# Attention scores of the heads with own keys: two passes over 128 rows and one shared pass over 64 rows in place of three passes over 96

## The chip, the cores and the metric

The kernel runs on one core of a Trainium2 chip. The metric is the time of one execution on the device, in microseconds (us). Five engines work side by side and meet at semaphores: TensorE (PE, with its weight loads as PEld), VectorE (DVE), ScalarE (ACT), GpSimd (POOL) and SyncE (SP, which here only issues DMAs). Transfers are issued from SP, ACT and POOL, each into a queue of its own.

## The reference, cut to what matters

The model has two layers. In each, 1280 tokens (256 of context, 1024 latent) go through attention with 16 heads in two groups and then through a mixture of experts. Eight heads (the MLA group) have their own keys: 64 numbers from a projection (nope) and 32 rotary numbers (rope) whose key side all eight heads share. The other eight (the GQA group) share two key heads of 64 numbers.

```python
q_mla = concatenate([q_nope, q_rope], -1)          # per head 64 + 32 = 96
k_mla = concatenate([k_nope, broadcast(k_rope)], -1)
s = einsum('bqhgd,bkhd->bhgqk', q, k) * scale
p = softmax(s, -1)
o = einsum('bhgqk,bkhd->bqhgd', p, v)
```

Context queries see the context keys alone (first layer only); latent queries see all 1280 keys.

## The kernel before, in words

The program runs layer by layer: `projections`, `attention`, `mix_and_route`, `routing`, `experts`. The change is in `attention` alone.

**Numbers in two parts.** Queries and keys lie in DRAM in two parts each, a high one (x = 0) and a low one (x = 1); a high part times a high part plus the two mixed products gives the score to nearly full precision. For an MLA head the contraction has 96 rows, so a score tile takes three passes over 96 rows (L1306 to L1317): K high by Q high, with a 97th row in which K holds ones and Q holds minus the row's maximum; K high by Q low; K low by Q high. `km` holds the keys of two pairs of heads, `q` the queries of five units.

**Units.** The work is cut into units (list U, L1022): a pair of heads by 4 tiles of 128 latent queries (`nq` = 512), 10 steps of 128 keys each; in the first layer a context unit of 2 steps follows every second pair. The pairs 0 to 3 are the MLA heads, so a layer has 8 latent MLA units; the first layer has two MLA context units as well. The pairs 4 to 7 are the GQA heads, whose score code (two passes) stays as it is.

**One step on TensorE**, in the order that the last loop of the PE block writes out by hand (L1369 to L1387): `scores(u, k)`, which is 6 matmuls of 512 columns for an MLA pair (two heads, three passes) into the two PSUM banks of `st`; at k = 6 `turn`, a transpose of the collected maxima; `begin` (L1279, at k = 0 to 5 for the next unit and at k = 8, 9 for the one after it), three matmuls into `sc` whose row maximum DVE takes (L1462); then at k = 0, 2, 5 and 8 `values` (L1344) for 2, 2, 3 and 3 steps, and at k = 1 `sums` (L1358). `values` puts one head on PSUM partitions 0 to 63 and the other on 64 to 127. ACT takes the exponential of `st` (L1403), DVE adds the results up (L1476). `begin` has one buffer: it waits until DVE has taken the maximum of the block before.

**The row of maxima.** After `turn`, ACT copies the 8 by 128 result to `nmT` (L1424) and `set_row` (L1182) spreads it by DMAs of 512 bytes, one per head and query tile, into row 96 of the next unit's queries. SP issues them, except half of those of unit 0, which ACT issues. `scores` of a unit's first step waits for them (`row_set`, L1294) ahead of its first matmul.

**What SP issues, in order.** At the start: unit 0's queries and pair 0's keys (the half of them that are nope rows; ACT issues the rope rows), then unit 1's high part, the row of unit 0, unit 1's low part, unit 2's queries, pair 1's keys, unit 3's queries. Then per unit: the queries of unit u + 4, after a change of pair the keys of the next pair, and at k = 6 the row of unit u + 1. POOL loads the values `va` once the first unit's low parts are there, and the GQA keys once the row of unit 0 is set. At the start ACT also writes the rows of ones (L1433, L1435).

Of the kernel before, what the change touches and what calls it, by code (L numbers as in the profile page):

```python
# [12 lines left out]
F32 = mybir.dt.float32  # L13
# [6 lines left out]
P = 128  # L20
# [983 lines left out]
def attention(nc, A, S, C, R, kept, layer):  # L1004
# [24 lines left out]
    AT = [sum(unit[3] for unit in U[:u]) for u in range(len(U) + 1)]  # L1029
    PT, QR, RC = 8, 5, 32  # L1030
    QB = P // 4
    SC = [(0, 512), (512, 1024), (1024, 1280)]
# [70 lines left out]
    with ExitStack() as cx:  # L1103
# [28 lines left out]
        ones_set, s_full, exp_done = sem("ones_set"), sem("s_full"), sem("exp_done")  # L1132
        a_full, max_done, nm_full, nm_out = sem("a_full"), sem("max_done"), sem("nm_full"), sem("nm_out")
        v_done, acc_done, op_taken = sem("v_done"), sem("acc_done"), sem("op_taken")
# [12 lines left out]
        def q_there(u, x):  # L1147

            return 16 * sum((2 if U[w][0] < G0 or x == 0 else 1) * (U[w][3] // NT or 2) for w in range(u % QR, u + 1, QR))

# [4 lines left out]
        def load_q(eng, u, x, part):  # L1155

            first_pair, t0, na, kb, nq = place(u)
            s, per = u % QR, 2 if kb == CT else 1
            tokens = slice(t0 * P, (t0 + na // per) * P)
            if first_pair >= G0 and x == 1 and part == 1:  # L1160
                return
            for j in range(per):
                pair, at = first_pair + j, slice(j * na // per, (j + 1) * na // per)
                if pair < G0 and part == 0:
                    src, dst = S["heads1"][:, x, pair, tokens], q[0:NOPE, s, x]
                elif pair < G0:
                    row = 2 * ROPE * (pair % 2)
                    src, dst = S["heads2"][row:row + 2 * ROPE, x, pair // 2, tokens], q[NOPE:QK, s, x]
                else:
                    src, dst = S["heads3"][:, part, pair - G0, tokens], q[part * HD:(part + 1) * HD, s, x]  # L1170
                eng.dma_start(dst[:, :, at, :].rearrange("p h a n -> p h (a n)").bitcast(F32),
                              src.rearrange("(h d) n -> d h n", h=2)).then_inc(q_loaded[s][x], 16)

        def load_k(eng, pair, x, part):

            if part == 0:
                src, dst = S["heads0"][:, x, pair, :].rearrange("(h d) n -> d h n", h=2), km[0:NOPE, pair % 2, x]
            else:
                src, dst = S["heads2"][0:ROPE, x, 3, :].unsqueeze(1).to_broadcast([ROPE, 2, NT * P]), km[NOPE:QK, pair % 2, x]
            eng.dma_start(dst.bitcast(F32), src).then_inc(k_loaded[pair % 2][x], 16)  # L1180

        def set_row(eng, v, heads):  # L1182
            pair, t0, na, kb, nq = place(v)
            at, x = (QK, 0) if pair < G0 else (HD, 1)
            eng.wait_ge(nm_out, T_NO[v] + 1)
            for h in heads:
                for a in range(na):
                    eng.dma_start(q[at:at + 1, v % QR, x, h, a, :].bitcast(F32),
                                  nmT[2 * a + h:2 * a + h + 1, T_NO[v] % 2, :].bitcast(F32)).then_inc(row_set[v % QR], 16)

        @block.sync
        def _(sp):
# [21 lines left out]
            load_q(sp, 2, 1, 0)  # L1214
            for x in range(2):
                for part in range(2):
                    load_q(sp, 3, x, part)
            for u in range(len(U)):
                pair = U[u][0]
                if u > 0:  # L1220
                    sp.wait_ge(s_full, AT[u])
                if u + 4 < len(U):
                    for x in range(2):
                        for part in range(2):
                            load_q(sp, u + 4, x, part)
                if pair >= G0 and U[u - 1][0] != pair:
                    part = slice((pair - G0) * KC // 4, (pair - G0 + 1) * KC // 4)
                    sp.dma_start(kept.front[:, :, :, :].rearrange("p a b n -> p (a b n)").rearrange("p (k n) -> p k n", k=KC)[:, part, :],
                                 A["w_o"][layer].rearrange("(a p) n -> p a n", p=P)[:, part, :]).then_inc(kept.w_loaded[pair - G0], 16)
                if pair and U[u - 1][0] != pair and pair + 1 < G0:  # L1230
                    for x in range(2):
                        for part in range(2):
# [14 lines left out]
        def _(pe):  # L1247
# [42 lines left out]
            def scores(u, k):  # L1290
                pair, t0, na, kb, nq = place(u)
                s, j = u % QR, AT[u] + k
                if k == 0:
                    pe.wait_ge(row_set[s], rows_set(u))  # L1294
                    pe.wait_ge(q_loaded[s][1], q_there(u, 1))
                    if pair < G0:
                        for p in (pair, pair + 1) if kb == CT else (pair,):
                            pe.wait_ge(k_loaded[p % 2][1], 32 * (p // 2 + 1))
                    else:
                        pe.wait_ge(g_loaded[1], 16)  # L1300
                if j >= 2:
# [3 lines left out]
                keys = slice(k * P, (k + 1) * P)  # L1305
                for h in range(2):  # L1306
                    for p, cols, tiles in ((pair, slice(0, nq), slice(0, na)),) if kb == NT or pair >= G0 else \
                            ((pair, slice(0, nq // 2), slice(0, na // 2)), (pair + 1, slice(nq // 2, nq), slice(na // 2, na))):
                        if pair < G0:
                            K = km[:, p % 2, :, h, keys]  # L1310
                            passes = [(K[0:QK + 1, 0], q[0:QK + 1, s, 0, h, tiles, :]), (K[0:QK, 0], q[0:QK, s, 1, h, tiles, :]),
                                      (K[0:QK, 1], q[0:QK, s, 0, h, tiles, :])]
                        else:
                            kv = (pair - G0) // 2
                            passes = [(kg[:, kv, keys], q[:, s, 0, h, tiles, :]), (kl[0:HD + 1, kv, keys], q[0:HD + 1, s, 1, h, tiles, :])]
                        for m, (kk, qq) in enumerate(passes):
                            ins = nc.tensor.matmul(st[:, j % 2, h, cols], kk, qq, start=(m == 0), stop=(m == len(passes) - 1))  # L1317
                ins.then_inc(s_full, 1)
# [75 lines left out]
        def _(act):  # L1394
# [32 lines left out]
            load_k(act, 0, 0, 1)  # L1427
            load_k(act, 0, 1, 1)
            load_q(act, 0, 1, 1)
            load_q(act, 1, 0, 1)  # L1430
            ones = C["ones"][:, 0:1]
            for s in range(2):
                nc.scalar.activation(km[QK:QK + 1, s, 0].rearrange("p h n -> p (h n)"),  # L1433
                                     ones[QK:QK + 1, :].to_broadcast([1, 2 * NT * P]), ACT.Copy).then_inc(ones_set, 1)
# [5 lines left out]
            for u, x in ((1, 1), (2, 0), (2, 1)):  # L1440
                load_q(act, u, x, 1)
            for u in range(len(U)):
# [66 lines left out]
        def _(pool):  # L1509
            pool.wait_ge(k_loaded[0][1], 32)  # L1510
            pool.wait_ge(q_loaded[0][1], q_there(0, 1))
# [1238 lines left out]
```

## Time and profile before

| | us |
|---|---|
| median of 3 runs | 3459.23 (3457.48 to 3462.58) |
| the profiled execution | 3460.31 |
| its span, first to last instruction | 3458.4 |
| TensorE busy | 3150.2 (91%) |
| VectorE busy | 2617.7 (76%) |
| ScalarE busy | 1777.9 (51%) |

How to read it: times are in us, durations of one instruction in ns where a row says "mean ns". A span is cut into instructions by engine; "idle before" is the time in which the engine did nothing ahead of an instruction, with what ended it. Matmuls are pipelined, so that two neighbours overlap in the rows and the distance between their starts is what one costs. The granted clock of TensorE is a share of 2.4 GHz: 1.00 or 0.50 of it. The attention of the first layer lies at 355 to 905 us of the span, its MLA part at 384 to 620 us; in the second layer the MLA part lies at 2094 to 2341 us.

### The profile page before, as it was taken

How to read it: one execution, taken by the hardware profiler on the slowest of the kernel's cores; microseconds unless marked ns; L12 is line 12 of the kernel's file. 1: busy time of each engine (PE TensorE's matmuls, PEld its weight loads, DVE VectorE, ACT ScalarE, POOL GpSimd, SP SyncE). 2: the span in 40 equal slices, each digit the busy share in tenths (PEclk: the TensorE clock that was granted, in tenths of full speed). 3: DMA queues.
4: the chain of work that ended last, by engine and by line, in shares of the span. 5: the costliest groups of instructions: out<-in, count | busy, mean ns of one | idle time of the engine just before them, and what ended most of it. 6: DMA issues, size and time to landing. Idle time of an engine off the chain costs nothing. (4 is left out here: it accounts for less than half of the span.)

```text
span 3458.4 us, 44535 instructions
## 1 busy us (share of the span) xinstructions
PE 3150.2 (91%) x14820; PEld 2254.5 (65%) x14820; DVE 2617.7 (76%) x2451; ACT 1777.9 (51%) x2048; POOL 1394.6 (40%) x1043
## 2 busy tenths in 40 slices
PE   6999699998895999999969979999989699999995
PEld 3776455544584888888847755554448488888882
DVE  3444566777687999999968857777868799999995
ACT  2333233343312888888844442334341388888883
POOL 2221011111212777777722210111111388888882
PEclk8999799999997999999989998999999799999997
DMA  7766723121545988879855556312134589799865
GB/s 293 261 243 209 190 76 73 56 69 52 196 147 199 367 310 353 312 292 385 338 189 171 162 157 157 77 43 71 41 113 181 218 301 380 297 364 353 327 257 215
DMA packets 288169, 734.59 MB, mean 212 GB/s; under 512 B 62440, under 2 KB 169360, under 8 KB 236712
## 3 DMA queue, kind: packets, MB, share of 16 engines
q0 software_dynamic: 109328, 502.86, 39.0%
q1 hardware_dynamic: 164344, 182.16, 17.2%
q10 hardware_dynamic: 14368, 47.99, 3.9%
q8 instruction: 63, 1.03, 0.1%
q14 instruction: 66, 0.54, 0.1%
HBM read 723.65 MB, written 124.37 MB: 245 GB/s over the span
## 5 line engine op out<-in xcount | busy, mean ns | idle before, releaser
L2414 DVE TENSOR_TENSOR ex_wl<-ex_back,ex_wh 128x2048 fp32r<-128x2048 f32 x288 | 652.2, 2291 | 94.5 <-ACT ex_wh L2328 94.5
L1403 ACT ACTIVATE at_pt<-at_st 128x1024 f32<-128x1024 f32 x328 | 335.3, 1024 | 545.0 <-PE at_st L1317 543.1
L2328 ACT ACTIVATE ex_wh<-ex_back 128x2048 fp32r<-128x2048 f32 x288 | 551.2, 1920 | 30.6 <-PE ex_vp L2259 17.2
L1462 DVE TENSOR_REDUCE at_nm<-at_sc 128x1 f32<-128x1280 f32 x246 | 365.5, 1486 | 198.5 <-PE at_sc L1279 195.3
L1476 DVE TENSOR_TENSOR at_acc<-at_acc,at_pt 128x1024 f32<-128x1024 f32 x256 | 322.7, 1260 | 99.7 <-ACT at_pt L1403 97.7
L2414 DVE TENSOR_TENSOR ex_wl<-ex_front,ex_wh 128x2048 fp32r<-128x2048 f32 x144 | 324.2, 2291 | 11.5 <-ACT ex_wh L2328 11.5
L2157 POOL DMA_INDIRECT ex_back<-in_w_down,piece_of x144 | 300.8, 2089 | 46.0 <-issue 43.4
L2328 ACT ACTIVATE ex_wh<-ex_front 128x2048 fp32r<-128x2048 f32 x144 | 275.2, 1922 | 84.5 <-SPq L2197 60.3
L1344 PE MATMUL at_op<-at_pt,at_va 128*64 128x512 f32 x1280 | 306.9, 609 | 0.2
L1317 PE MATMUL at_st<-at_q,at_km 96*128 96x512 f32 (+3 forms) x1008 | 265.6, 404 | 4.5 <-DVE at_nm L1462 4.0
L1317 PEld LDWEIGHTS at_st<-at_q,at_km 96*128 96x128 f32 (+1 forms) x1008 | 179.4, 192 | 98.0 <-issue 56.0
L2277 PE MATMUL ex_yp<-ex_wh,ex_hh 128*128 128x512 f32 x576 | 233.5, 405 | 1.8 <-ACT ex_hh L2332 1.8
L2257 PE MATMUL ex_vp<-ex_wh,ex_xh 128*128 128x512 f32 x576 | 231.7, 402 | 0.0
L2257 PE MATMUL ex_gp<-ex_wh,ex_xh 128*128 128x512 f32 x576 | 225.2, 391 | 5.1 <-DVE ex_xl L2405 4.7
L2278 PE MATMUL ex_yp<-ex_wl,ex_hh 128*128 128x512 f32 x576 | 228.1, 396 | 0.0
L2259 PE MATMUL ex_vp<-ex_wh,ex_xl 128*128 128x512 f32 x576 | 225.5, 391 | 0.0
L2259 PE MATMUL ex_gp<-ex_wh,ex_xl 128*128 128x512 f32 x576 | 225.2, 391 | 0.0
L2258 PE MATMUL ex_gp<-ex_wl,ex_xh 128*128 128x512 f32 x576 | 224.8, 390 | 0.0
L2258 PE MATMUL ex_vp<-ex_wl,ex_xh 128*128 128x512 f32 x576 | 224.4, 390 | 0.0
L2282 PE MATMUL ex_yp<-ex_wh,ex_hl 128*128 128x512 f32 x576 | 180.9, 396 | 0.0
L1344 PEld LDWEIGHTS at_op<-at_pt,at_va 128*64 128x64 f32 x1280 | 81.0, 137 | 146.3 <-issue 129.4
L874 PE MATMUL zp<-w_in,hP 128*128 128x480 f32 x360 | 158.9, 585 | 10.2 <-ACT hP L475 10.1
(320 smaller groups left out, 6692.3 us busy)
## 6 DMA issues: line engine op xcount, KB each, us to landing
ad_w<-in_w_ada POOLq DMA_DIRECT2D x48, 1024.0 KB, 9.9
heads<-T SPq DMA_DIRECT2D x80, 512.0 KB, 7.6
at_q<-heads SPq DMA_DIRECT2D x80, 256.0 KB, 4.2
at_km<-heads SPq DMA_DIRECT2D x16, 640.0 KB, 10.0
mr_ot<-o_s SPq DMA_DIRECT2D x18, 512.0 KB, 5.3
h_s<-mr_h ACTq DMA_DIRECT2D x18, 512.0 KB, 2.7
cy<-y_s POOLq DMA_DIRECT2D x9, 1024.0 KB, 7.4
at_rinv<-inv_s POOLq DMA_DIRECT2D x68, 128.0 KB, 2.9
```

Source lines behind the costliest of these rows:

```text
L1317: ins = nc.tensor.matmul(st[:, j % 2, h, cols], kk, qq, start=(m == 0), stop=(m == len(passes) - 1))
L1344: ins = nc.tensor.matmul(op[VD * h:VD * h + VD, 0:nq], va[:, k, col * VD:(col + 1) * VD], pt[:, j % PT, h, 0:nq], start=(k == 0), stop=(k ...
L1403: nc.scalar.activation(pt[:, j % PT, :, 0:nq], st[:, j % 2, :, 0:nq], ACT.Exp).then_inc(exp_done, 1)
L1462: nc.vector.tensor_reduce(nm[:, v % 3, s:s + 1], bank[:, 0:kb * P], AX.X, ALU.max, negate=True).then_inc(max_done, 1)
L1476: nc.vector.tensor_tensor(out, before, pt[:, j % PT, :, 0:nq], ALU.add).then_inc(acc_done, 1)
L2157: pool.indirect_dma_start(early.raw(u, p).rearrange("p a n -> p (a n)"), None, w, bass.IndirectOffsetOnAxis(R["wi"][:, p % 2, b:b + 1], 0) ...
L2257: nc.tensor.matmul(out[:, :], xh[:, k, :], wh[:, q, j, :], start=(k == 0), stop=False)
L2258: nc.tensor.matmul(out[:, :], xh[:, k, :], wl[:, q, j, :], start=False, stop=False)
L2259: ins = nc.tensor.matmul(out[:, :], xl[:, k, :], wh[:, q, j, :], start=False, stop=(k == KC - 1))
L2277: nc.tensor.matmul(out, hh[:, 2 * k + c, :], W[0][:, c, cols], start=(k == 0 and c == 0), stop=False)
L2328: nc.scalar.activation(wh[:, q], early.raw(u, p), ACT.Copy).then_inc(hi_done, 1)
L2414: nc.vector.tensor_tensor(wl[:, q], early.raw(u, p), wh[:, q].bitcast(F32), ALU.subtract).then_inc(lo_done, 1)
```

## The change

The 96 rows of one product leave 32 of the array's 128 rows unused. The three products have 288 rows together: the change lays them into 128 + 128 + 32. Pass one holds K high (96 rows) and the rope rows of K low, against Q high and Q high's rope rows again. Pass two holds K high and the lower half of K low's nope rows, against Q low and the lower half of Q high's nope rows. Left are the upper 32 nope rows of K low by Q high and the row of ones by maxima. They go into new tiles `kc` and `qc`, head 0 on partitions 0 to 32 and head 1 on 64 to 96, the rows between filled with zeros, as two matmuls of 64 rows, one on each half of the array. So a step has 4 matmuls over 128 rows and 2 over 64 in place of 6 over 96 or 97, all with 512 columns, and as many weight loads as before. The row of maxima goes to `qc`, and the wait for it stands behind the four matmuls over 128 rows.

Rows that stand twice are loaded twice: the low part of a pair's keys is 6 DMAs instead of 2 (960 KB more, by the shapes), that of a latent unit's queries also 6 instead of 2 (384 KB more). POOL clears the rows between with four memsets, for which ACT's rows of ones and SP's first `set_row` wait.

```diff
+    HALF, LOW, REST = P // 2, NOPE // 2, 6
...
+        kc = sb("kc", [P, 2, NT * P], F32R)
+        qc = sb("qc", [P, QR, 4, P], F32R)
...
@@ load_q
+                    if part == 0:
+                        src, dst = nope[x], q[0:NOPE, s, x]
+                    elif part == 1:
+                        src, dst = rope[x], q[NOPE:QK, s, x]
+                    elif part == 2:
+                        src, dst = rope[0], q[QK:P, s, 0]
+                    elif part == 3:
+                        src, dst = nope[0][0:LOW], q[QK:P, s, 1]
+                    else:
+                        h = part - 4
+                        eng.dma_start(qc[HALF * h:HALF * h + LOW, s, at, :].rearrange("p a n -> p (a n)").bitcast(F32),
+                                      nope[0][LOW:NOPE, h, :]).then_inc(q_loaded[s][x], 16)
+                        continue
...
@@ load_k
+            elif part == 2:
+                src, dst = rope[1], km[QK:P, pair % 2, 0]
+            elif part == 3:
+                src, dst = nope[1][0:LOW], km[QK:P, pair % 2, 1]
             else:
-                src, dst = S["heads2"][0:ROPE, x, 3, :].unsqueeze(1).to_broadcast([ROPE, 2, NT * P]), km[NOPE:QK, pair % 2, x]
+                h = part - 4
+                src, dst = nope[1][LOW:NOPE, h, :], kc[HALF * h:HALF * h + LOW, pair % 2, :]
...
@@ sync
-            load_k(sp, 0, 1, 0)
-            load_q(sp, 0, 1, 0)
+            for part in (0, 3, 4, 5):
+                load_k(sp, 0, 1, part)
+                load_q(sp, 0, 1, part)
             sp.wait_ge(R["tail_stored"], 48 * (layer + 1))
             load_q(sp, 1, 0, 0)
+            sp.wait_ge(last_clear, 2)
             for v in early:
                 set_row(sp, v, (0,))
-            load_q(sp, 1, 1, 0)
+            for part in (0, 3, 4, 5):
+                load_q(sp, 1, 1, part)
             load_q(sp, 2, 0, 0)
             for x in range(2):
-                for part in range(2):
+                for part in range(REST if x else 2):
                     load_k(sp, 1, x, part)
...
@@ tensor, scores
                 if k == 0:
-                    pe.wait_ge(row_set[s], rows_set(u))
                     pe.wait_ge(q_loaded[s][1], q_there(u, 1))
...
-                for h in range(2):
-                    for p, cols, tiles in ...
+                for p, cols, tiles in where:
+                    for h in range(2):
                         if pair < G0:
-                            K = km[:, p % 2, :, h, keys]
-                            passes = [(K[0:QK + 1, 0], q[0:QK + 1, s, 0, h, tiles, :]), (K[0:QK, 0], q[0:QK, s, 1, h, tiles, :]),
-                                      (K[0:QK, 1], q[0:QK, s, 0, h, tiles, :])]
+                            passes = [(km[:, p % 2, x, h, keys], q[:, s, x, h, tiles, :]) for x in range(2)]
...
+                    if pair < G0:
+                        if k == 0:
+                            pe.wait_ge(row_set[s], rows_set(u))
+                        for h in range(2):
+                            rows = slice(HALF * h, HALF * (h + 1))
+                            ins = nc.tensor.matmul(st[:, j % 2, h, cols], kc[rows, p % 2, keys], qc[rows, s, tiles, :], start=False, stop=True)
...
@@ scalar
+            act.wait_ge(last_clear, 2)
+            for h in range(2):
+                at = HALF * h + LOW
+                nc.scalar.activation(kc[at:at + 1, :, :].rearrange("p s n -> p (s n)"),
+                                     ones[at:at + 1, :].to_broadcast([1, 2 * NT * P]), ACT.Copy).then_inc(ones_set, 1)
...
@@ gpsimd
+            for h in range(2):
+                rows = slice(HALF * h + LOW, HALF * (h + 1))
+                nc.gpsimd.memset(kc[rows, :, :].rearrange("p s n -> p (s n)").bitcast(F32), 0.0)
+                nc.gpsimd.memset(qc[rows, :, :, :].rearrange("p s a n -> p (s a n)").bitcast(F32), 0.0).then_inc(last_clear, 1)
```

## Rows read from the trace of the kernel before

**Rows 1.** The page: the span, and DVE's two large groups of attention.
```profile
span 3458.4 us, 44535 instructions
...
L1462 DVE TENSOR_REDUCE at_nm<-at_sc 128x1 f32<-128x1280 f32 x246 | 365.5, 1486 | 198.5 <-PE at_sc L1279 195.3
L1476 DVE TENSOR_TENSOR at_acc<-at_acc,at_pt 128x1024 f32<-128x1024 f32 x256 | 322.7, 1260 | 99.7 <-ACT at_pt L1403 97.7
```

**Rows 2.** Stretch, length, busy PE, PEld, DVE, ACT, POOL; clock; DMA share; GB/s.
```profile
2094.00:2341.00 247.00, 241.54 (x1046) 142.42 (x1047) 177.59 (x141) 89.92 (x102) 29.76 (x45) 0.99 0.33 80
```

**Rows 3.** PE's timeline of one latent MLA unit, second layer: start, us, what.
```profile
2158.25 1.94 PE L1344 MATMUL at_op<-at_pt,at_va 128*64 128x512 f32 x8
2160.12 1.66 PE L1317 MATMUL at_st<-at_q,at_km 97*128 97x512 f32 x6
2161.61 0.75 PE L1279 MATMUL at_sc<-at_km,at_q 96*128 96x512 f32 x3
2162.29 0.64 PE L1358 MATMUL at_op<-at_acc,c_ones 128*32 128x256 f32 x8
...
2168.42 0.76 PE L1279 MATMUL at_sc<-at_km,at_q 96*128 96x512 f32 x3
2169.01 1.58 PE L1317 MATMUL at_st<-at_q,at_km 97*128 97x512 f32 x6
2170.76 0.86 PE L1279 MATMUL at_sc<-at_km,at_q 96*128 96x512 f32 x3 [0.17 <-DVE at_nm L1462]
...
2173.29 0.85 PE L1279 MATMUL at_sc<-at_km,at_q 96*128 96x512 f32 x3 [0.29 <-DVE at_nm L1462]
2174.07 2.80 PE L1344 MATMUL at_op<-at_pt,at_va 128*64 128x512 f32 x12
2176.80 1.66 PE L1317 MATMUL at_st<-at_q,at_km 97*128 97x512 f32 x6
...
2178.33 3.01 PE L1317 MATMUL at_st<-at_q,at_km 97*128 97x512 f32 x12
```

**Rows 4.** PE's timeline in the projections: another number format, same array shape.
```profile
1905.20 0.38 PE L882 MATMUL zp<-w_lo,hH 128*128 128x480 f32 x1
1905.42 0.38 PE L883 MATMUL zp<-w_hi,hL 128*128 128x480 f32 x1
1905.63 0.60 PE L925 MATMUL tp<-c_ident,k_tok 128*128 128x128 f32 x4
```

**Rows 5.** PE's waits at 2095 to 2345 us: total, times, longest.
```profile
PE at_sc L1279 <- DVE at_nm L1462: 5.6, 24, 0.7
```

**Rows 6.** Stretches at the start of attention, and DMA around them.
```profile
2065.00:2080.00 15.00, 4.22 (x10) 2.89 (x11) 3.17 (x3) 6.89 (x3) 0.00 (x0) 0.50 1.00 251
2080.00:2095.00 15.00, 10.59 (x25) 6.43 (x25) 11.28 (x8) 1.55 (x2) 2.28 (x4) 0.50 0.68 246
2095.00:2110.00 15.00, 14.67 (x56) 10.07 (x55) 9.71 (x8) 5.12 (x5) 0.56 (x1) 0.87 1.03 229
411.00:419.00 8.00, 6.64 (x30) 3.55 (x29) 4.61 (x5) 1.65 (x2) 0.00 (x0) 1.00 0.04 7
```

**Rows 7.** SP's timeline of DMA issues, second layer.
```profile
2096.20 12.07 SPq L1171 DMA_DIRECT2D at_q<-heads  x9
2117.43 4.98 SPq L1188 DMA_DIRECT2D at_q<-at_nmT  x8
```

**Rows 8.** PE's timeline where unit 1 begins, first and second layer.
```profile
418.75 1.58 PE L1317 MATMUL at_st<-at_q,at_km 97*128 97x512 f32 x6
...
2125.07 1.67 PE L1317 MATMUL at_st<-at_q,at_km 97*128 97x512 f32 x6 [0.49 <-DMA at_q<-at_nmT]
```

**Rows 9.** DMA issues at 2080 to 2082 us: KB each, us to landing.
```profile
at_va<-v_s POOLq DMA_DIRECT2D x1, 3200.0 KB, 11.4
```

**Rows 10.** POOL's groups by line: a memset.
```profile
L383 POOL MEMSET ad_row<- 128x3072 f32 x1 | 2.7, 2701 | 0.0
```

**Rows 11.** PE's timeline after a short idle time, first layer.
```profile
550.85 5.35 PE L1344 MATMUL at_op<-at_pt,at_va 128*64 128x512 f32 x12
```

More of the change, by code:

```diff
@@ L1147, in q_there @@
         def q_there(u, x):
-            return 16 * sum((2 if U[w][0] < G0 or x == 0 else 1) * (U[w][3] // NT or 2) for w in range(u % QR, u + 1, QR))
+            return 16 * sum(((REST if x else 2) if U[w][0] < G0 else 2 - x) * (U[w][3] // NT or 2) for w in range(u % QR, u + 1, QR))
         def stored(u):
@@ L1159, in load_q @@
             tokens = slice(t0 * P, (t0 + na // per) * P)
-            if first_pair >= G0 and x == 1 and part == 1:
+            if first_pair >= G0 and part > 1 - x:
                 return
@@ L1163, in load_q @@
                 pair, at = first_pair + j, slice(j * na // per, (j + 1) * na // per)
-                if pair < G0 and part == 0:
-                    src, dst = S["heads1"][:, x, pair, tokens], q[0:NOPE, s, x]
-                elif pair < G0:
+                if pair >= G0:
+                    src, dst = S["heads3"][:, part, pair - G0, tokens].rearrange("(h d) n -> d h n", h=2), q[part * HD:(part + 1) * HD, s, x]
+                else:
                     row = 2 * ROPE * (pair % 2)
-                    src, dst = S["heads2"][row:row + 2 * ROPE, x, pair // 2, tokens], q[NOPE:QK, s, x]
-                else:
-                    src, dst = S["heads3"][:, part, pair - G0, tokens], q[part * HD:(part + 1) * HD, s, x]
@@ L1171, in load_q @@
-                eng.dma_start(dst[:, :, at, :].rearrange("p h a n -> p h (a n)").bitcast(F32),
-                              src.rearrange("(h d) n -> d h n", h=2)).then_inc(q_loaded[s][x], 16)
+                    nope = [S["heads1"][:, y, pair, tokens].rearrange("(h d) n -> d h n", h=2) for y in range(2)]
+                    rope = [S["heads2"][row:row + 2 * ROPE, y, pair // 2, tokens].rearrange("(h d) n -> d h n", h=2) for y in range(2)]
+                    if part == 0:
[6 more added lines that the diff above has]
+                        src, dst = nope[0][0:LOW], q[QK:P, s, 1]
+                    else:
+                        h = part - 4
+                        eng.dma_start(qc[HALF * h:HALF * h + LOW, s, at, :].rearrange("p a n -> p (a n)").bitcast(F32),
+                                      nope[0][LOW:NOPE, h, :]).then_inc(q_loaded[s][x], 16)
+                        continue
@@ L1174, in load_k @@
+                eng.dma_start(dst[:, :, at, :].rearrange("p h a n -> p h (a n)").bitcast(F32), src).then_inc(q_loaded[s][x], 16)
         def load_k(eng, pair, x, part):
+            nope = [S["heads0"][:, y, pair, :].rearrange("(h d) n -> d h n", h=2) for y in range(2)]
+            rope = [S["heads2"][0:ROPE, y, 3, :].unsqueeze(1).to_broadcast([ROPE, 2, NT * P]) for y in range(2)]
             if part == 0:
-                src, dst = S["heads0"][:, x, pair, :].rearrange("(h d) n -> d h n", h=2), km[0:NOPE, pair % 2, x]
-            else:
-                src, dst = S["heads2"][0:ROPE, x, 3, :].unsqueeze(1).to_broadcast([ROPE, 2, NT * P]), km[NOPE:QK, pair % 2, x]
+                src, dst = nope[0], km[0:NOPE, pair % 2, x]
+            elif part == 1:
+                src, dst = rope[0], km[NOPE:QK, pair % 2, x]
+            elif part == 2:
+                src, dst = rope[1], km[QK:P, pair % 2, 0]
+            elif part == 3:
+                src, dst = nope[1][0:LOW], km[QK:P, pair % 2, 1]
+            else:
+                h = part - 4
+                src, dst = nope[1][LOW:NOPE, h, :], kc[HALF * h:HALF * h + LOW, pair % 2, :]
@@ L1183, in set_row @@
             pair, t0, na, kb, nq = place(v)
[L1184 removed]
             eng.wait_ge(nm_out, T_NO[v] + 1)
             for h in heads:
+                at = HALF * h + LOW
                 for a in range(na):
[L1188 removed]
+                    row = qc[at:at + 1, v % QR, a, :] if pair < G0 else q[HD:HD + 1, v % QR, 1, h, a, :]
+                    eng.dma_start(row.bitcast(F32),
                                   nmT[2 * a + h:2 * a + h + 1, T_NO[v] % 2, :].bitcast(F32)).then_inc(row_set[v % QR], 16)
@@ L1223, in _ @@
                     for x in range(2):
-                        for part in range(2):
+                        for part in range(REST if x else 2):
                             load_q(sp, u + 4, x, part)
@@ L1231, in _ @@
                     for x in range(2):
-                        for part in range(2):
+                        for part in range(REST if x else 2):
                             load_k(sp, pair + 1, x, part)
@@ L1316, in scores @@
                         for m, (kk, qq) in enumerate(passes):
-                            ins = nc.tensor.matmul(st[:, j % 2, h, cols], kk, qq, start=(m == 0), stop=(m == len(passes) - 1))
+                            ins = nc.tensor.matmul(st[:, j % 2, h, cols], kk, qq, start=(m == 0), stop=(m == 1 and pair >= G0))
+                    if pair < G0:
+                        if k == 0:
+                            pe.wait_ge(row_set[s], rows_set(u))
+                        for h in range(2):
+                            rows = slice(HALF * h, HALF * (h + 1))
+                            ins = nc.tensor.matmul(st[:, j % 2, h, cols], kc[rows, p % 2, keys], qc[rows, s, tiles, :], start=False, stop=True)
                 ins.then_inc(s_full, 1)
@@ L1427, in _ @@
             load_k(act, 0, 0, 1)
-            load_k(act, 0, 1, 1)
-            load_q(act, 0, 1, 1)
+            for part in (1, 2):
+                load_k(act, 0, 1, part)
+                load_q(act, 0, 1, part)
             load_q(act, 1, 0, 1)
             ones = C["ones"][:, 0:1]
-            for s in range(2):
-                nc.scalar.activation(km[QK:QK + 1, s, 0].rearrange("p h n -> p (h n)"),
-                                     ones[QK:QK + 1, :].to_broadcast([1, 2 * NT * P]), ACT.Copy).then_inc(ones_set, 1)
+            act.wait_ge(last_clear, 2)
+            for h in range(2):
+                at = HALF * h + LOW
+                nc.scalar.activation(kc[at:at + 1, :, :].rearrange("p s n -> p (s n)"),
+                                     ones[at:at + 1, :].to_broadcast([1, 2 * NT * P]), ACT.Copy).then_inc(ones_set, 1)
             nc.scalar.activation(kl[HD:HD + 1, :, :].rearrange("p h n -> p (h n)"),
@@ L1439, in _ @@
                 set_row(act, v, (1,))
-            for u, x in ((1, 1), (2, 0), (2, 1)):
-                load_q(act, u, x, 1)
+            for u, x, part in ((1, 1, 1), (1, 1, 2), (2, 0, 1), (2, 1, 1), (2, 1, 2)):
+                load_q(act, u, x, part)
             for u in range(len(U)):
```

14 lines of the change are left out of this document (8 added, 6 removed).

## The prediction

> **What bounds the kernel now.** I read the page first, for the span, then the stretches of the two MLA parts, then PE's timeline of one unit, then its waits, and last the DMA side of the start of attention. In the MLA part of the second layer TensorE is busy 241.5 of 247 us at full clock, VectorE 178, the DMA engines a third of the time [rows 2]; the first layer's looks the same. So PE sets the pace, and the reader is to see how little it idles: its waits for DVE's maxima are 24 of together 5.6 us [rows 5]. They lie where one `scores` alone stands between two `begin`s: from 2168.42 to 2170.76 is 2.34 us, from there to 2173.29 is 2.53 us, although `begin` and six matmuls are only 0.59 + 1.43 = 2.02 us of work [rows 3]. DVE needs 1.49 us for the maximum and 1.26 us for a sum [rows 1]. Per unit three steps are bound that way (k = 0, 4, 5); in the other seven, `values` or `sums` or a missing `begin` stands between, and PE's own time counts. With 8 latent MLA units a layer that is 16 x 7 = 112 steps where PE time is worth its full price.
>
> **The slot removed.** Twelve score matmuls last 3.01 us, six 1.58 us, so one costs 1.43 / 6 = 0.24 us [rows 3]. Whether it has 96 or 128 rows should not matter, since columns set the length: 128-row matmuls of 480 columns start 0.22 us apart [rows 4]. The step goes from six matmuls to four plus a pair. That a pair can share the array is seen in `values`, where the two heads lie on two halves of the columns: 12 matmuls take 2.80, 8 take 1.94, so 0.215 us each [rows 3], less than the 0.24 us of a score matmul, although there each number is worked in full precision and not in the short format. I take the pair of row halves to cost one slot: 0.24 us saved a step, 112 x 0.24 = 27 us, and 1 us for the four context steps, whose pieces are half as long and twice as many. Together -28 us. Weight loads stay six a step and hide under the matmuls.
>
> **The change of array shape.** The score matmuls fill the array; the new pair uses it as two halves. What such a change costs is in the rows of `values`: eight starts take 2158.25 to 2160.12 = 1.87 us where 8 x 0.215 is 1.72, so 0.15 us more; the `begin` ahead of a column-split group takes 0.68 us to the next start (2161.61 to 2162.29), ahead of scores 0.59 (2168.42 to 2169.01), 0.09 more; the scores behind a split group last 1.66 against 1.58, 0.08 more [rows 3]. In and out: 0.32 us. It isn't the number format, since passing from one format to another at the same array shape takes no longer than before (0.21 us from 1905.42 to 1905.63) [rows 4]. The new pair stands between scores and whatever comes next, mostly `begin` or scores over the full array, so it adds one way in and one way out in nearly every step. The trace has no row-split matmul. Its price lies between nothing (if only splitting columns costs) and 0.32 us plus a lost slot of 0.24 (if the halves' weight loads can't run ahead). I take 0.32, by the nearest row, the column split. Then a step is 0.24 shorter and 0.32 longer: +0.08 x 112 = +9 us, and about +1 for the context steps, together **+10 us**. The three DVE-bound steps take either without a trace: 2.02 + 0.08 stays under 2.34.
>
> The Trainium skill (TensorEngine Tiling (Array Packing), Key Properties) says that changing the tiling mode, unlike changing the tile, drains TensorE. It makes no difference between rows and columns, so by it the sum is the +10; if it held for columns alone, the sum would be -28. The trace agrees for columns.
>
> **The DMAs behind which the row of maxima stands.** This is the other large term. SP issues in order into one queue. Between the row of unit 0 and that of unit 1 it now issues 384 KB more for each of the units 1 to 4 and 960 KB more for pair 1's keys (a few of them on ACT's queue): 2496 KB, 2.56 MB. The DMA engines are full there, at 229 GB/s (share 1.03 at 2095 to 2110 us) [rows 6], so that is 11.2 us. Ahead of it 1344 KB more are loaded for unit 0 and pair 0, in a stretch that is full too, at 251 GB/s [rows 6]: 5.5 us, by which POOL's `va` load starts later. It takes 11.4 us [rows 9] and then runs into the next loads; a third of 2080 to 2095 us was free [rows 6], so I count 3 of the 5.5 us. Together the queue is 14.2 us longer when the row of unit 1 comes. SP's nine query issues from 2096.20 take 12.07 us, over 1 us each where eight row issues take 4.98 [rows 7], so its queue is full already. In the second layer PE even now waits 0.49 us for that row, until 2125.07 [rows 8]. It would land at 2139.3. The wait is moved behind four matmuls, so PE comes to it at 2125.07 - 0.49 + 0.96, or 0.6 later by the +0.08 of seven steps: 2126.1. **13 us idle.** In the first layer DMA is quiet from 411 us (share 0.04) [rows 6]; with 14.2 us and 1 us for the row itself it lands at 426.2, and PE is there at 418.75 [rows 8] + 0.96 + 0.6 = 420.3: **6 us**. After an idle time of that kind the clock is at half for a while: at 550.85 twelve `values` matmuls take 5.35 us in place of 2.80 [rows 3, 11]. I take 2.5 us for each layer, 5 in all. Bounds of this term: 0, if the additional rows find free room, and 30, if all 5.5 us count and clock losses double.
>
> **What is hidden.** POOL's four memsets have 2560 columns; 3072 take 2.70 us [rows 10], so they last some 9 us, to 2074 us, and then ACT's three rows of ones, 6.9 us in all [rows 6], end at 2081. They are needed after the first `turn`, ahead of SP's first row at 2089. If that cover were gone, they would cost what they are late. SP's additional first issues, eight instead of two at 0.63 us (4.98 / 8) [rows 7], end well ahead of it too. Later units: six or so more issues on SP are 4 us of a unit of 31 us, and the larger key loads (2.9 MB and 1.2 MB of queries, 18 us at 229 GB/s) end before the next row is due, and PE comes to the wait 0.96 us later than now. The first `begin` needs the first loads of both queues only, which keep their place.
>
> **Sum.** 3460.3 (the profiled execution; its span is 3458.4) + 10 + 19 + 5 = 3494.3. That execution is 1.1 us over the median, so 3493.
>
> **The rivals.**
> - *The shape change is free, the row stalls.* -28, but PE comes 1.7 us earlier to both waits, so they are 23 us and the clock 5: 0 in sum, 3460. For it: nothing here shows row splitting to cost. Against: the column split does, in each of its groups. Chance 0.22.
> - *The shape change is free and the row is not late* (the side of faster): the place is the same pair and the same wait, the price -28, and it decides once in and out cost under 0.24 us and the additional 2.56 MB move at well over 229 GB/s, or SP's queue lets the rows pass. 3431. Against: the existing wait of 0.49 us. Chance 0.10.
> - *The halves don't share* (the change doesn't do what it says): the two matmuls run one behind the other and nothing drains: no slot saved, and about 25 us of stalls and clock, 3484. Chance 0.06.
> - *They drain and don't share*: 0.32 x 112 = 36, 4 for context, 24 of stalls: 3523. Chance 0.04.
> - *Forecast*: 0.58.
>
> **How the numbers follow.** About 0.2% (7 us) is what a measurement of this kernel can tell from no change. Faster: the second rival and a part of the first where the stalls are short: 0.16. Within: the rest of the first but a little, 0.13. Slower: 0.71. The forecast's own range is 3475 to 3508 (stalls 5 less or 14 more). To leave out no more than 2 in 10, the range goes down to 3446, into the first rival with its stalls halved, and up to 3508.
>
> **What would show it.** Right: in a unit's timeline the start of a 64-row pair lies about 0.1 us late, the next `begin` or score later as well, and a step outside the DVE waits lasts 0.08 us longer; the pair's two starts lie a few ns apart. At the first step of unit 1 PE waits for the row DMAs, 13 us in the second layer and 6 in the first, with the DMA share near 1.0 all the while, and the half clock follows. Wrong: even spacing of 0.24 through the pair, waits for maxima that grow from 0.17 and 0.29 to 0.4 and 0.5 us (the saving turning into waits there), or a row that lands in time. The GQA units and all other stages should keep their lengths.

## The result, and the profile after

The changed kernel takes 3503.02 us (median of 4, 3497.94 to 3507.94) against 3459.39: ratio 1.0127, 95% interval 1.0112 to 1.0142: slower, by far more than the 0.2% that the prediction takes for measurable, and near the upper end of its range (3508). The profiled execution took 3497.94 us and is the fastest of the four; its span is 37.6 us longer than that of before. From the first `begin` to the last GQA score, the first layer's attention went from 533.0 to 553.7 us and the second's from 485.4 to 505.7: 41 us. The GQA part took 239.9 and 219.1 us and now takes 239.3 and 219.9, so the loss is in the MLA part: 21.4 us in the first layer and 19.5 in the second. In the profiled execution some 5 us came back behind the experts (from their last matmul to the next one of PE it is 13.6 us for 18.7), which isn't explained; the medians are 43.6 us apart.

The page after, to set beside [rows 1]: matmuls and weight loads are as many as before, PE is busy 24 us more, DVE as long as before.

```profile
span 3496.0 us, 44643 instructions
...
PE 3174.5 (91%) x14820; PEld 2216.7 (63%) x14820; DVE 2617.6 (75%) x2451; ACT 1779.3 (51%) x2048; POOL 1352.6 (39%) x1051
```

PE's timeline of a steady unit after, second layer; it answers to [rows 3]:

```profile
2202.59 1.94 PE L1378 MATMUL at_op<-at_pt,at_va 128*64 128x512 f32 x8
2204.46 1.20 PE L1345 MATMUL at_st<-at_q,at_km 128*128 128x512 f32 x4
2205.59 0.50 PE L1351 MATMUL at_st<-at_qc,at_kc 64*128 64x512 f32 x2
2206.02 0.86 PE L1308 MATMUL at_sc<-at_km,at_q 96*128 96x512 f32 x3
2206.72 1.10 PE L1345 MATMUL at_st<-at_q,at_km 128*128 128x512 f32 x4
2207.76 0.50 PE L1351 MATMUL at_st<-at_qc,at_kc 64*128 64x512 f32 x2
2208.47 0.85 PE L1308 MATMUL at_sc<-at_km,at_q 96*128 96x512 f32 x3 [0.21 <-DVE at_nm L1499]
```

Its two matmuls start 4 ns apart, and the pair lasts 0.50 us in all, as one matmul does, so it shares the array. But it costs 0.43 us to the next start, and it starts 1.04 us after the first of four full matmuls (2206.72 to 2207.76) that are worth 0.93; the `begin` behind it takes 0.70 to the next start where it took 0.59 between scores [rows 3]. The waits for DVE grew by 0.04 and 0.05 us only. From one such wait to the same one a unit later it is 2176.49 to 2208.47, 31.98 us; before it was 30.98, 2170.76 [rows 3] to this row:

```profile
2201.74 0.73 PE L1279 MATMUL at_sc<-at_km,at_q 96*128 96x512 f32 x2 [0.17 <-DVE at_nm L1462]
```

The start of attention in the second layer, PE's timeline where unit 1 begins; it answers to [rows 8, 11]:

```profile
2150.77 1.09 PE L1345 MATMUL at_st<-at_q,at_km 128*128 128x512 f32 x4
2159.13 0.80 PE L1351 MATMUL at_st<-at_qc,at_kc 64*128 64x512 f32 x2 [7.27 <-DMA at_qc<-at_nmT]
2159.86 1.44 PE L1308 MATMUL at_sc<-at_km,at_q 96*128 96x512 f32 x3
2161.22 3.68 PE L1378 MATMUL at_op<-at_pt,at_va 128*64 128x512 f32 x8
2164.84 1.73 PE L1345 MATMUL at_st<-at_q,at_km 128*128 128x512 f32 x4
```

The stretches around it (columns as in [rows 6]):

```profile
2119.00:2134.00 15.00, 13.67 (x48) 7.15 (x46) 7.88 (x6) 4.72 (x5) 1.79 (x3) 0.80 1.05 250
2134.00:2149.00 15.00, 14.45 (x62) 6.88 (x61) 11.53 (x10) 5.27 (x6) 0.00 (x0) 1.00 1.03 269
2149.00:2157.00 8.00, 2.86 (x13) 1.60 (x11) 2.62 (x2) 1.02 (x1) 0.00 (x0) 0.93 1.07 240
2157.00:2161.00 4.00, 1.87 (x5) 1.12 (x5) 0.00 (x0) 1.02 (x1) 0.00 (x0) 0.50 0.91 202
```

Four full matmuls of unit 1 go out, then PE idles 7.27 us for the row while the DMA engines are full (1.07), and what follows runs at a clock of 0.50: the pair 0.80 for 0.50, `begin` 1.44 for 0.84, `values` 3.68 for 1.94, the scores 1.73 for 1.20. From the pair to the next pair it is 7.36 us (to 2166.49) where a steady step has 4.2, so 3.2 us are lost. SP's timeline shows the queue; it answers to [rows 7]. Its last loads ahead of the row are issued until 2144.6, nearly a unit after the first, with stalls of several us in the rows x6 and x2, and the eight row DMAs stand behind them. Their issue is hardly late: it begins 2.8 us after `turn` (2141.91) where it was 1.4 before. But from the end of the issues to the end of the wait it is 9.5 us (2149.66 to 2159.13) where it was 2.7 (2122.41 to 2125.07 [rows 7, 8]); the row waits for the transfers ahead of it.

```profile
2125.57 10.42 SPq L1187 DMA_DIRECT2D at_q<-heads  x6
2136.03 3.73 SPq L1184 DMA_DIRECT2D at_qc<-heads  x2
2139.80 3.88 SPq L1187 DMA_DIRECT2D at_q<-heads  x6
2143.73 0.90 SPq L1184 DMA_DIRECT2D at_qc<-heads  x2
2144.67 4.99 SPq L1213 DMA_DIRECT2D at_qc<-at_nmT  x8
```

In the first layer PE waits 2.57 us at the same place, and the clock falls there too (the stretch is in the columns of [rows 6]):

```profile
427.27 0.50 PE L1351 MATMUL at_st<-at_qc,at_kc 64*128 64x512 f32 x2 [2.57 <-DMA at_qc<-at_nmT]
...
428.48 3.55 PE L1378 MATMUL at_op<-at_pt,at_va 128*64 128x512 f32 x8
...
430.00:433.00 3.00, 3.00 (x10) 0.95 (x6) 0.08 (x1) 0.60 (x1) 0.00 (x0) 0.65 0.00 1
```

`values` takes 3.55 us for 1.94, and the next pair starts 5.87 us after this one (at 433.14) for 4.2: 1.7 us are lost.

PE's waits (total, times, longest), second layer first, from 2110 to 2400 us, which takes in 15 us of the GQA part, then the first, 383 to 660. The row is awaited twice in each layer, at unit 1 (7.3 and 2.6 us) and already at unit 0 (1.1 and 1.5). The 3.7 us for DVE in the first layer are new.

```profile
PE at_st L1351 <- DMA at_qc<-at_nmT: 8.4, 2, 7.3
PE at_sc L1308 <- DVE at_nm L1499: 7.2, 25, 0.7
...
PE at_sc L1308 <- DVE at_nm L1499: 8.7, 19, 3.7
PE at_st L1351 <- DMA at_qc<-at_nmT: 4.1, 2, 2.6
```

These 3.7 us lie in the first step of the first layer's unit 4, the second of pair 1; the expectations of e3, e5 and e7 below call it unit 3. The timeline of all engines there, and the stretch behind it:

```profile
500.87 0.51 POOL L1567 DMA_DIRECT2D at_dc<-den_s  x1 [2.21 <-DMA den_s<-at_den]
502.64 0.34 DVE L1519 RECIPROCAL at_rc<-at_dc 32x32 f32<-32x32 f32 x1 [5.69 <-DMA at_dc<-den_s]
502.91 1.42 DVE L1499 TENSOR_REDUCE at_nm<-at_sc 128x1 f32<-128x1280 f32 x1
...
504.38 1.43 PE L1308 MATMUL at_sc<-at_km,at_q 96*128 96x512 f32 x3 [3.67 <-DVE at_nm L1499]
...
504.40:510.00 5.60, 5.60 (x13) 2.13 (x14) 2.55 (x2) 0.52 (x1) 2.30 (x3) 0.50 0.16 50
```

The divisors of a finished unit go out to DRAM and back in by small DMAs from POOL. They come late, DVE stands in order at their reciprocal for 5.69 us, and the maximum that `begin` awaits stands behind it. The half clock follows here too (0.50). From its first score to the next unit's, unit 4 lasts 38.3 us where its neighbour without a wait, unit 3, has 31.9.

### The profile page after: what moved, and what is told of

Read it like the earlier page. It is cut to its first block and busy times, and to the rows that moved or that the text cites. A ratio compares the mean times of both kernels' runs of the same rounds, so it can differ in the third digit from the quotient of the medians.

```text
span 3496.0 us, 44643 instructions
## 1 busy us (share of the span) xinstructions
PE 3174.5 (91%) x14820; PEld 2216.7 (63%) x14820; DVE 2617.6 (75%) x2451; ACT 1779.3 (51%) x2048; POOL 1352.6 (39%) x1051
## 5 line engine op out<-in xcount | busy, mean ns | idle before, releaser
L1378 PE MATMUL at_op<-at_pt,at_va 128*64 128x512 f32 x1280 | 313.1, 619 | 0.2
L2198 POOL DMA_INDIRECT ex_back<-in_w_down,piece_of x144 | 282.8, 1964 | 48.0 <-issue 43.4
L1345 PE MATMUL at_st<-at_q,at_km 128*128 128x512 f32 (+1 forms) x672 | 195.9, 414 | 4.0 <-DVE at_nm L1499 4.0
L2204 POOL DMA_INDIRECT y_s<-ex_y,row_to x72 | 170.4, 2367 | 35.0 <-issue 20.7
L1345 PEld LDWEIGHTS at_st<-at_q,at_km 128*128 128x128 f32 x672 | 115.5, 193 | 86.9 <-issue 61.9
```

What stands on the lines that cost most here:

```text
L1378: ins = nc.tensor.matmul(op[VD * h:VD * h + VD, 0:nq], va[:, k, col * VD:(col + 1) * VD], pt[:, j % PT, h, 0:nq], start=(k == 0), stop=(k ...
L2198: pool.indirect_dma_start(early.raw(u, p).rearrange("p a n -> p (a n)"), None, w, bass.IndirectOffsetOnAxis(R["wi"][:, p % 2, b:b + 1], 0) ...
```

## The experiments

All eight start from the changed kernel. Attention is compared by units and by its length (first layer, second layer), because the runs differ by up to 10 us elsewhere: from the first `begin` to the last GQA score, and, as the MLA part, to the first GQA score. The MLA part is the better measure: the GQA part, whose score code no run changes, lasts anything from 237.6 to 245.4 us in the first layer and from 218.1 to 224.3 in the second. Each length is read from one execution.

| kernel | unit, us | attention, us | MLA part, us | longest wait for the row, second layer | time, us (ratio to before) |
|---|---|---|---|---|---|
| before | 30.98 | 533.0, 485.4 | 293.0, 266.3 | 0.5 | 3459.4 |
| the change | 31.98 | 553.7, 505.7 | 314.4, 285.8 | 7.3 | 3503.0 (1.0127) |
| e1 row ahead of queries | 31.97 | 552.6, 497.7 | 313.1, 275.9 | 1.2 | 3495.0 (1.0102, 1.0085 to 1.0119) |
| e2 full array | 30.90 | 535.6, 501.1 | 297.6, 279.7 | 9.3 | 3500.5 (other experts) |
| e3 no additional loads | 31.97 | 541.7, 497.9 | 299.9, 276.4 | none | 3478.5 (1.0067, 1.0041 to 1.0093) |
| e4 pair late | 31.06 | 546.1, 501.1 | 305.6, 279.9 | 8.7 | 3482.6 (1.0061, 1.0044 to 1.0077) |
| e5 loads moved | 31.97 | 544.5, 494.4 | 303.5, 276.1 | 1.5 | 3484.0 (1.0077, 1.0052 to 1.0103) |
| e6 one half | 33.54 | 559.5, 517.7 | 314.3, 294.3 | 1.5 | 3546.7 (one execution, other experts) |
| e7 late and moved | 31.07 | 539.2, 487.7 | 298.1, 269.9 | 0.2 | 3469.5 (1.0034, 1.0019 to 1.0049) |
| e8 hybrid | 30.90 | 536.0, 491.0 | 298.7, 266.9 | 0.5 | 3464.0 (1.0004, 0.9992 to 1.0017; other experts) |

**The full array in place of two halves (e2).**

```diff
-                            rows = slice(HALF * h, HALF * (h + 1))
-                            ins = nc.tensor.matmul(..., kc[rows, p % 2, keys], qc[rows, s, tiles, :], ...)
+                            ins = nc.tensor.matmul(..., kc[:, p % 2, keys], qc[:, s, tiles, :], ...)
```

> The changed kernel with the two matmuls of the third pass over all 128 rows of the array instead of 64 each (each head's third product then also takes in the other head's rows; the exponential is of a tenth of the score so that it stays finite; loads, waits and number of instructions are the same). Theory (leaving and entering the full-array shape costs 0.3 to 0.4 us a step, sharing gives back 0.24): the steady unit of the second layer, 31.98 us now and 30.97 before the change, comes back to 30.9 to 31.0 us, about 1 us a unit, and the two matmuls start 0.23 us apart without the 0.1 us on either side. Rival (the step is longer because 128-row passes or the larger operands are slower): the unit stays near 32 us or grows by the slot that is no longer shared, to 33.6. Attention alone is to be compared, since other scores lead to other experts.

PE's timeline of e2:

```profile
2227.04 1.19 PE L1345 MATMUL at_st<-at_q,at_km 128*128 128x512 f32 x4
2228.07 0.63 PE L1350 MATMUL at_st<-at_qc,at_kc 128*128 128x512 f32 x2
2228.54 0.74 PE L1308 MATMUL at_sc<-at_km,at_q 96*128 96x512 f32 x3
2229.11 1.09 PE L1345 MATMUL at_st<-at_q,at_km 128*128 128x512 f32 x4
2230.04 0.63 PE L1350 MATMUL at_st<-at_qc,at_kc 128*128 128x512 f32 x2
```

Two matmuls one behind the other cost 0.47 us (2228.07 to 2228.54), 0.04 more than the shared pair's 0.43. What goes are 0.11 ahead (1.04 becomes 0.93, 2229.11 to 2230.04) and 0.13 behind (`begin` 0.57 for 0.70). The unit is back at 30.9. So 128 rows cost nothing against 96, and the whole +1.0 us a unit is the passage to another array shape and back. The row waits of the second layer stayed, 9.3 us at unit 1 and 1.5 at unit 0.

**Both on one half (e6).** `rows = slice(0, HALF)` for both heads.

> The changed kernel with both matmuls of the pair on rows 0 to 63, one half of the array (the second head then takes the first head's rows in its third product; the exponential is of a tenth of the score). They can't share any more. Theory (two halves share: their starts are 4 ns apart and the pair takes one slot): starts 0.22 to 0.24 us apart, and each of the seven steps that DVE doesn't bind is that much longer: units of 33.4 to 33.7 us where they are 31.98. Rival (the pair's time is the change of shape alone and the halves run one behind the other anyway): units stay at 31.98.

The pair, in PE's timeline of e6:

```profile
2222.28 1.20 PE L1345 MATMUL at_st<-at_q,at_km 128*128 128x512 f32 x4
2223.41 0.73 PE L1351 MATMUL at_st<-at_qc,at_kc 64*128 64x512 f32 x2
2224.07 0.84 PE L1308 MATMUL at_sc<-at_km,at_q 96*128 96x512 f32 x3
```

0.66 us from the pair's start to `begin` instead of 0.43: sharing is real and worth 0.23, and 33.54 us a unit, as expected. The short wait for the row in the table is no gain: the half clock lasts until 2161 us here, unit 0 of the second layer is 6.4 us longer than in the changed kernel (39.5 for 33.1), and PE comes to unit 1's row that much later.

**The pair behind `begin` (e4).**

```diff
                     scores(u, k)          # the four full matmuls
                     for v, s in ahead(u, k):
                         begin(v, s)
+                    shared(u, k)          # the pair; ahead of turn at k = 6
                     if k == 0 and u > 0:
```

> The changed kernel with the shared pair of latent units issued behind begin instead of ahead of it (except at k = 6, where turn follows). At k = 0, 1, 2, 5 and 8 the pair then stands right ahead of values or sums, which split the array too, so one return to the full array falls away in each. Theory (each change of array shape has its price, about 0.17 us): five times 0.17 us a unit less, so units of 31.1 to 31.3 us where they are 31.98, together 11 to 14 us, about 3490; the row is also awaited 0.7 us later. Rival (the price belongs to a passage from row halves to column halves as much as to one by the full array, and the first matmul of each shape pays it): only 0.1 us is saved at each, units of 31.5. Rival (the exponential, 0.7 us later, holds up values): units stay at 32 or grow.

PE's timeline of e4, k = 0 and 1:

```profile
2215.79 0.85 PE L1308 MATMUL at_sc<-at_km,at_q 96*128 96x512 f32 x3
2216.57 0.51 PE L1365 MATMUL at_st<-at_qc,at_kc 64*128 64x512 f32 x2
2217.01 1.94 PE L1392 MATMUL at_op<-at_pt,at_va 128*64 128x512 f32 x8
2218.88 1.18 PE L1345 MATMUL at_st<-at_q,at_km 128*128 128x512 f32 x4
2219.89 0.74 PE L1308 MATMUL at_sc<-at_km,at_q 96*128 96x512 f32 x3
```

The unit fell by 0.9 us to 31.06. That is 0.18 for each of the five returns to the full array that went, but only as a mean. Step by step, k = 1, 2 and 8 are 0.23, 0.18 and 0.19 shorter. There a return went and nothing else bounds the step, so these three show its price: about 0.2 us, and from row halves to column halves costs one change, not two. Of the other two, k = 5 gains nothing and k = 0 0.08, as DVE bounds them. The rest, 0.11 and 0.10, comes at k = 3 and 9, where no return went: the pair now stands at the end of the step, and its way out falls into k = 4 and 0, which wait for DVE anyway. The time fell more than forecast (3483 against 3490): 20 us, of which the MLA parts show 15; the other 5 lie outside them and aren't explained.

**No additional loads (e3).** `REST = 2`; the rows that aren't loaded are cleared once.

> The changed kernel without the additional loads: parts 2 to 5 of keys and queries aren't loaded, their rows are filled with zeros once, by POOL and DVE (leaves out the product of key low by query high). All matmuls, their shapes and the waits stay. Theory (two causes add up): the shape's cost stays, units of the second layer at 31.98 us, and what the loads cost goes: no wait for the row at unit 0, at most 0.5 us at unit 1, and the 3.7 us wait for DVE in the first layer's unit 3 gone too; together 24 to 28 us of 44, so attention is 16 to 20 us longer than before the change. Rival (the loads cost only at unit 1): 13 us go and the rest of the lead-in and the DVE wait stays. Rival (the loads slow the steady units): units get shorter than 31.9.

Units stay at 31.97, every wait for the row is gone and so is the long wait for DVE. The MLA parts are 6.8 and 10.1 us longer than before, 17 together, as expected (16 to 20; by all of attention it is 21, the rest in the GQA part). So about 17 of the 41 us are the shape's, as 16 units of 1.0 say too, and 24 the loads'. The rival that put them all at unit 1 falls: the wait at unit 0 and the one for DVE went too.

**The row ahead of the queries (e1).** Unit 3's and 4's queries behind unit 1's row.

> The changed kernel, with one thing moved: SP issues the queries of units 3 and 4 behind the row of maxima of unit 1 instead of ahead of it (2304 KB less in the queue ahead of the row, 10 us at 229 GB/s). Theory (the row waits in the queue behind the additional loads): PE's wait for the row at unit 1 of the second layer, 7.3 us now, and of the first, 2.6 us, are both gone or under 0.5 us, and with them the half clock behind it; the units after that stay at 31.98 us. Sum: 10 us in the second layer, 3 to 4 in the first, so about 3490 (3503 now). Rival (the row is late because the clearing, the row issues or the row's own way are slow, not because of what is ahead of it): both waits stay, about 3503.

PE's waits of e1, second layer and then first:

```profile
PE at_st L1353 <- DMA at_qc<-at_nmT: 1.2, 1, 1.2
...
PE at_sc L1310 <- DMA at_q<-heads: 6.2, 1, 6.2
```

In the second layer the wait at unit 1 is gone and the MLA part 9.9 us shorter, for 10 expected (attention 8.0). In the first layer I had overlooked that a `begin` at k = 8 of unit 0 is already unit 3's there, as unit 2 is the context unit: it now waits 6.2 us for the queries that I had moved, and the MLA part is only 1.4 us shorter. The expectation of -14 missed for that (measured 3495 for 3490), the cause stands.

**Loads by need (e5).** Ahead of unit 1's row only the high parts of pair 1 and unit 3; a later pair's low keys in the second unit of the pair before.

```diff
-                if pair and U[u - 1][0] != pair and pair + 1 < G0:
-                    for x in range(2):
-                        for part in range(REST if x else 2):
-                            load_k(sp, pair + 1, x, part)
+                if pair and U[u][3] == NT and pair + 1 < G0:
+                    x = int(U[u - 1][0] == pair)
+                    for part in range(REST if x else 2):
+                        load_k(sp, pair + 1, x, part)
```

> The changed kernel with loads moved on SP, so that what a begin needs soon comes first and the rest behind a row: at the start only pair 1's high keys and unit 3's high queries stay ahead of unit 1's row, the low parts and unit 4 come behind it; later the high keys of the next pair are loaded in a pair's first unit and the low ones in its second. Theory (the rest of the loss is the queue): no wait for the row at unit 1 in either layer and none for queries as the first trial had in the first layer (6.2 us); the 3.7 us wait for DVE in the first layer's unit 3 goes, since that unit's collision of loads with the small transfers of the divisors is halved. The wait at unit 0, 1.5 and 1.1 us, stays. Second layer -10 us, first layer -4 and -6: about 3483 (3503 now), with units still at 31.98. Rival (the DVE wait has another cause): -14, 3489.

PE's waits of e5 in the first layer:

```profile
PE at_sc L1314 <- DVE at_nm L1505: 6.2, 23, 0.5
...
PE at_st L1357 <- DMA at_qc<-at_nmT: 1.7, 1, 1.7
```

The longest DVE wait is 0.5 us again, unit 4 lasts 31.9 us where it had 38.3, and only unit 0's row is still awaited. Measured 3484.0, expected 3483. That run's times lie wide (3471.75 to 3499.31); the MLA parts, 10.9 and 9.8 us shorter for 10 and 10 expected, carry the reading.

**Both (e7).**

> Both at once: the pair behind begin, and the loads moved. By the sum of the parts: the pair late gave 3483, of which 10 to 12 us of waiting and half clock at unit 1 of the second layer and 6 us at unit 3 of the first are left: about 3465, with units of 31.06 us. The kernel before the change has 3460 and units of 30.97, so even then the change gives nothing. Rival (the two moves pay for the same thing): 3475 or more. It would beat the kernel before only if units came under 30.9 us.

3469.5 for 3465 expected, still slower than before by 0.34%; its nine times reach from 3461 to 3483. No wait for the row over 0.5 us is left.

**What is the most that the packing could give (e8).** Split at k = 0, 1, 2, 5, 8, full at the others.

```diff
-                    rows = slice(HALF * h, HALF * (h + 1))
+                    rows = slice(HALF * h, HALF * (h + 1)) if k in (0, 1, 2, 5, 8) else slice(0, P)
```

> The kernel with the pair late and the loads moved, and in addition the pair of latent units split into halves only at k = 0, 1, 2, 5 and 8, where values or sums stand behind it; at k = 3, 4, 6, 7 and 9 its two matmuls take all 128 rows (there each head's third product also takes in the other head's rows, and the exponential is of a tenth of the score everywhere). It asks what the packing could give at best. Theory (a split pair is worth a slot of 0.24 less its changes of shape, 0.18 us each in the late trial): the isolated pairs cost what they cost in full form, the others save 0.05 us each, so units of 30.6 to 30.7 us; against 30.97 before that is 5 us in 16 units, under what a measurement tells. Rival (with fewer changes of shape the saving shows in full): units of 29.9 or less, 17 us. Rival (the waits for DVE take it up): 30.9. Attention alone counts, since other scores lead to other experts.

PE's timeline of e8, k = 3, 4 and 5:

```profile
2203.32 0.75 PE L1314 MATMUL at_sc<-at_km,at_q 96*128 96x512 f32 x3
2203.91 0.64 PE L1371 MATMUL at_st<-at_qc,at_kc 128*128 128x512 f32 x2
2204.38 1.08 PE L1351 MATMUL at_st<-at_q,at_km 128*128 128x512 f32 x4
2205.65 0.85 PE L1314 MATMUL at_sc<-at_km,at_q 96*128 96x512 f32 x3 [0.19 <-DVE at_nm L1523]
...
2208.32 0.85 PE L1314 MATMUL at_sc<-at_km,at_q 96*128 96x512 f32 x3 [0.42 <-DVE at_nm L1523]
```

30.90 us, not 30.65: the third rival holds. At k = 1 and 2 a split pair saves 0.04 to 0.05 against before, at k = 9 and 0 together 0.04, but the wait for DVE at k = 5 is 0.42 us where it was 0.29 [rows 3], and the stretch from k = 3 to 5 is 0.10 longer. The unit is 0.08 us shorter than before; yet e2, which splits nothing, has the same 30.90, so that isn't the packing's gain. In time there is no difference from before.

## Why the prediction was right, point by point

The forecast was 3493, slower by the change of array shape and by the row of maxima. Both causes hold; each was mis-sized, in opposite directions, and two costs that the forecast took for hidden made up the difference. In the sum the right direction comes from the right mechanism; that it is only 10 us off is in part luck.

**The slot and the array shape.** The forecast had 0.24 us saved and 0.32 us paid a step. The saving was right (0.23, e6). The price was about 0.4: 0.11 ahead of the pair, 0.2 in the pair itself (0.43 for a slot of 0.23), and 0.1 or a little more behind. The term that was mis-sized is the price taken from the column split: each of its three marks in [rows 3], 0.09, 0.15 and 0.08, comes out larger for the pair. That row halves cost more than column halves is all that this shows, not why. A free step pays 0.15 to 0.18 net where 0.08 was forecast, and k = 6, where the pair stands ahead of `turn`, 0.05. So a unit is 1.00 us longer and not 0.6: +16 us in 16 units in place of +9. The two context units are 0.65 us longer each, 1.3 for about 1 forecast. The Trainium skill's rule (TensorEngine Tiling (Array Packing), Key Properties), that a change of tiling mode drains TensorE, agrees for rows too in that each change has a price: e2 takes the changes away and 1.08 us a unit with them, e4 takes one away at k = 1, 2 and 8 and 0.18 to 0.23 us at each. That the engine drains meanwhile no row shows. The rivals in which the change of shape is free fall, the one without sharing too.

**The row.** The mechanism was right, the waits were 7.3 and 2.6 us instead of 13 and 6. Counted from the first score, the row landed at 41.5 us (2159.13 - 2117.65) where 45.3 was forecast (2139.3 - 2094.0): the engines moved 240 to 269 GB/s there, not the 229 of [rows 6]; why they were slower then isn't shown. And PE came later, at 34.2 us (7.27 earlier) for 32.1, since its own first unit was longer. The half clock cost 3.2 us behind the long wait and 1.7 behind the short one, 4.9 together for the forecast 5.

**What was missed.** The wait for the row at unit 0 (1.1 and 1.5 us): the row lands while `va` is loaded, now later than before, and I had counted only its issue. Beyond the shape's 1.0, unit 0 is 1.1 us longer than before in the second layer and 2.1 in the first. In the first layer that is the wait and the half clock, which lasts longer for it (e3, without the wait, is 2.9 us shorter there); in the second e3's unit 0 is no shorter (33.9 for 33.1), since its clock stays at half longer, so what the wait costs there is open. And the small transfers of the divisors, which the larger key load delays until DVE and then PE stand: unit 4 of the first layer lasts 38.3 us with the loads and 31.9 without (e3), 6.3 us, of which 3.5 are the longer wait and 2.9 the half clock behind it. I had said that those loads end before the next row is due, and hadn't looked for what else was waiting. Together these 9 us made up for the row's smaller waits (9.4 us more than before for 19 forecast), and that was luck.

**What was hidden.** The clearing was: POOL's four memsets took 8.2 us, not 9, the rows of ones followed, and `turn` came when it came before, 13.4 us after the first `begin`. The steps bound by DVE took the pair for nothing, as stated: those waits hardly changed.

## What to carry to other kernels

Two small matmuls that share the array save one slot, 0.23 us here; alone between full matmuls they pay two changes of shape, some 0.2 us each, more than the slot. Count the changes of shape in a step before counting the slots, and put the split work beside other split work, though here even that (e7, e8) only came back to the time before. Pairs of several steps gathered into one group, with one way in and out for all, weren't tried. When rows are laid out twice to fill an array, cost their loads by who stands behind them in the same queue and by every small transfer that is awaited meanwhile, not by the mean share of the DMA engines, which was a third here [rows 2].

## What the runs showed of the hardware

Going from a pair on row halves straight to groups on column halves costs one change of shape: 0.18 to 0.23 us less than by way of the full array, at the three steps of a unit where nothing else bounds (e4). A `turn` with its 8 columns between full matmuls costs far less: in e2 the next score starts 0.03 us after it, and the four scores take 1.01 us to the pair where they take 0.93 elsewhere. Matmuls over 128 rows start as close as those over 96, 0.23 us (e2). Every idle time of PE over 2.5 us that the change brought was followed by a fall of the granted clock to half: behind 7.3 us it was 0.50 from 2157 to 2166, behind 3.7 us 0.50 from 504.4 to 510, behind 2.6 us it was 0.65 on the mean of 430 to 433, with `values` at 3.55 us for 1.94. These cost 3.2, 2.9 and 1.7 us beside the idle time itself.
